# Held-back weight loads and a new product order in the opening stage of an 8-core hybrid encoder step

**Profile.** One profiled execution on the slowest core, in us unless ns is written; L12 is line 12 of the kernel. 1 busy time (PEld: TensorE's weight loads), 2 busy tenths in 40 slices (PEclk: granted clock), 3 DMA queues, 4 the chain that ended last, 5 costly groups with the idle time before them and its releaser, 6 DMA issues.

```text
span 536.9 us, 10959 instructions; the slowest of 8 cores (529.3 to 536.9 us)
## 1 busy us (share of the span) xinstructions
PE 521.8 (97%) x4402; PEld 500.6 (93%) x4402; DVE 403.2 (75%) x745; ACT 318.1 (59%) x558; POOL 48.4 (9%) x82
## 2 busy tenths in 40 slices
PE   7999999898999999999999999988999999999997
PEld 6978877798999999999999999977999999999997
DVE  3779788668777777777555557998869999998773
ACT  6855456666544454445444456886557777777540
POOL 2224445012000000000001110000020000000000
PEclk9999999999999999999999999998999999999999
DMA  8986543215876665655665576401766888788860
GB/s 228 309 235 164 193 147 116 73 64 184 256 231 190 195 180 178 193 190 177 193 190 175 178 261 226 155 12 41 238 194 203 301 275 271 251 254 242 271 201 18
DMA packets 29890, 102.75 MB, mean 191 GB/s; under 512 B 3440, under 2 KB 5488, under 8 KB 29696
## 3 DMA queue, kind: packets, MB, share of 16 engines
q1 hardware_dynamic: 28512, 98.77, 58.8%
q10 hardware_dynamic: 1328, 3.29, 1.7%
HBM read 100.81 MB, written 1.46 MB: 190 GB/s over the span
## 4 chain that ended last, share of the span: by engine, by line
PE 90%; DVE 5%; DMA 2%; ACT 2%; issue 1%; SPq 0%; DVEq 0%; ACTq 0%
PE ps L345 81%; PE ps L499 5%; DMA x<-x_d 2%; DVE sco L1176 1%; DVE wlo L915 1%; PE ps L435 1%; PE ps L487 1%; DVE xs L946 1%; DVE sco L1186 1%; PE ps L570 0%; PE ps L616 0%; DVE ptl L1191 0%; PE ps L596 0%; PE ps L439 0%; DVE xhl L920 0%
## 5 line engine op out<-in xcount | busy, mean ns | idle before, releaser
L915 DVE TENSOR_TENSOR wlo<-raw,whi 128x1024 fp32r<-128x1024 f32 x176 | 215.6, 1230 | 73.2 <-ACT whi L681 72.8
L345 PE MATMUL ps<-xhl,whi 128*128 128x256 f32 (+3 forms) x1440 | 249.8, 305 | 2.7 <-DVE xhl L920 0.8
L681 ACT ACTIVATE whi<-raw 128x1024 fp32r<-128x1024 f32 x176 | 184.8, 1054 | 103.4 <-PE ps L345 101.9
L345 PEld LDWEIGHTS ps<-xhl,whi 128*128 128x128 f32 x1440 | 208.8, 189 | 7.8 <-issue 2.1
L345 PE MATMUL ps<-xhl,wlo 128*128 128x160 f32 (+3 forms) x928 | 171.8, 264 | 0.0
L345 PEld LDWEIGHTS ps<-xhl,wlo 128*128 128x128 f32 x928 | 146.6, 190 | 0.0
L345 PE MATMUL ps<-hid,whi 128*128 128x256 f32 (+1 forms) x528 | 108.1, 303 | 0.0
L345 PE MATMUL ps<-hid,wlo 128*128 128x256 f32 (+1 forms) x352 | 91.3, 259 | 0.0
L345 PEld LDWEIGHTS ps<-hid,whi 128*128 128x128 f32 x528 | 87.3, 190 | 0.0
L345 PEld LDWEIGHTS ps<-hid,wlo 128*128 128x128 f32 x352 | 66.8, 190 | 0.0
L499 PE MATMUL ps<-xs,dw 128*32 128x256 f32 (+1 forms) x512 | 29.3, 380 | 1.5 <-DVE xs L946 1.1
(11 more groups left out here) (165 smaller groups left out, 500.1 us busy)
## 6 DMA issues: line engine op xcount, KB each, us to landing
raw<-w_d SPq DMA_DIRECT2D x176, 512.0 KB, 4.6
dw<-dw_d SPq DMA_DIRECT2D x8, 512.0 KB, 6.0
bias<-bias_d ACTq DMA_DIRECT2D x1, 2048.0 KB, 9.0
x<-x_d SPq DMA_DIRECT2D x4, 286.0 KB, 7.2
y_d<-x SPq DMA_DIRECT2D x8, 80.0 KB, 3.4
sbias<-sbias_d ACTq DMA_DIRECT2D x1, 320.0 KB, 4.1
conv_d<-st SPq DMA_DIRECT2D x1, 240.0 KB, 2.1
small<-small_d SPq DMA_DIRECT2D x1, 209.0 KB, 9.3
```

What stands on the lines that cost most here:

```text
L345: return nc.tensor.matmul(o, w[:, wc], src, start=start, stop=stop)
L681: nc.scalar.activation(whi[wslot(n)][:], raw[n % RAW][:], ACT.Copy).then_inc(w_hi, 1)
L915: nc.vector.tensor_tensor(wlo[wslot(n)][:], raw[n % RAW][:], f(whi[wslot(n)][:]), ALU.subtract).then_inc(w_lo, 1)
```

**Starting point.**

| | us |
|---|---|
| median of 3 runs | 537.52 (537.19 to 539.48) |
| the profiled execution | 538.75 |
| its span, slowest core (core 6) | 536.9 |
| its spans, all cores | 529.3 to 536.9 |
| TensorE matmul busy in the span | 521.8 (97%) |
| VectorE busy | 403.2 (75%) |
| ScalarE busy | 318.1 (59%) |
| GpSimd busy | 48.4 (9%) |

**Computes.**

```python
hp = rms_norm(xp, g_mix[0])              # x * rsqrt(mean(x*x) + eps) * g
u = hp @ w_pw1[0] + b_pw1[0]             # 1024 -> 2 * 1024
a, gate = jnp.split(u, 2, axis=-1)
g = a * jax.nn.sigmoid(gate)
c = depthwise_conv(g, w_dw[0], width=31) + b_dw[0]
```

**Change tried.** SyncE issues the weight loads behind the first only when the first has landed. The first gate tile has its own order of products (`first`), in which low products are mixed in between the high ones. GpSimd squares input pair 1 itself and also adds pair 2 to its sums, so that TensorE sums one pair fewer. The second tile's split (`hi(1)`) now stands ahead of ScalarE's squares of pairs 2 and 3, and the mean's matmuls stand inside the second tile, between its high and low weight products.

```diff
--- before.py
+++ after.py
@@ -37,13 +37,18 @@
 N_OF = (NE, NT, NK, NQ)
 
 
-POOL_SUMS = (1, 3, 3, 3)
+POOL_SUMS = (2, 3, 3, 3)
 
 
 def sums_done(e):
 
     return sum(POOL_SUMS[:e + 1])
 
+
+
+def squares_done(e, j):
+
+    return 4 * e + j + 1 - (j > 0 or e > 0)
 
 
 C_G = {"mix0": 0, "ffn0": 8, "mix1": 16, "ffn1": 24}
@@ -62,7 +67,6 @@
 LAG = 4
 PRODUCTS = ((0, 0), (0, 1), (1, 0))
 SIZE = {2: P, 3: TS}
-FILL = {2: 3, 4: 1, 6: 1}
 
 
 def ffn_order(l):
@@ -256,6 +260,7 @@
         xh_ready, xl_ready, sq_ready, ss_ready, rs_ready = (sem(n) for n in (
             "xh_ready", "xl_ready", "sq_ready", "ss_ready", "rs_ready"))
         x_part, y_part, q_sum, y_ready = (sem(n) for n in ("x_part", "y_part", "q_sum", "y_ready"))
+        own_sq = sem("own_sq")
         g_ready, half_out = sem("g_ready"), sem("half_out")
         xs_dve, xs_act, xs_pool, dw_in = sem("xs_dve"), sem("xs_act"), sem("xs_pool"), [sem(f"dw_in{i}") for i in range(2)]
         sig_ready, sig_masked, gx_ready, gx_whole = (sem(n) for n in ("sig_ready", "sig_masked", "gx_ready", "gx_whole"))
@@ -344,7 +349,7 @@
             def product(o, w, wc, src, start=False, stop=False):
                 return nc.tensor.matmul(o, w[:, wc], src, start=start, stop=stop)
 
-            def proj(tag, c0, n, hi, lo, fresh=None):
+            def proj(tag, c0, n, hi, lo, fresh=None, between=None):
 
                 m = N_AT[tag]
                 b = take(tag)
@@ -354,12 +359,12 @@
                 pe.wait_ge(w_hi, m + 1)
                 for k in range(KD):
                     if fresh:
-                        if tag == ("g", 0) and k in FILL:
-                            spin(FILL[k])
                         pe.wait_ge(fresh[0], fresh[2] + k + 1)
                     product(o, wh, cols[k], hi[:, k, c0:c0 + n], start=(k == 0))
                     if not fresh:
                         product(o, wh, cols[k], lo[:, k, c0:c0 + n])
+                if between:
+                    between()
                 pe.wait_ge(w_lo, m + 1)
                 for k in range(KD):
                     ins = product(o, wl, cols[k], hi[:, k, c0:c0 + n], stop=(not fresh and k == KD - 1))
@@ -367,6 +372,38 @@
                     for k in range(KD):
                         pe.wait_ge(fresh[1], fresh[2] + k + 1)
                         ins = product(o, wh, cols[k], lo[:, k, c0:c0 + n], stop=(k == KD - 1))
+                ins.then_inc(t_full, 1)
+
+            def first():
+
+                b = take(("g", 0))
+                o = ps[:, b, 0:NE]
+                cols = [slice(P * k, P * (k + 1)) for k in range(KD)]
+
+                def high(k):
+                    pe.wait_ge(xh_ready, k + 1)
+                    product(o, whi[0], cols[k], xh[:, k, 0:NE], start=(k == 0))
+
+                def low(k):
+                    pe.wait_ge(xl_ready, k + 1)
+                    return product(o, whi[0], cols[k], xl[:, k, 0:NE], stop=(k == KD - 1))
+
+                pe.wait_ge(w_hi, 1)
+                for k in range(2):
+                    high(k)
+                    low(k)
+                high(2)
+                spin(3)
+                pe.wait_ge(w_lo, 1)
+                for k in range(3):
+                    product(o, wlo[0], cols[k], xh[:, k, 0:NE])
+                for k in range(3, KD):
+                    high(k)
+                    product(o, wlo[0], cols[k], xh[:, k, 0:NE])
+                    if k > 3:
+                        low(k - 2)
+                for k in (KD - 2, KD - 1):
+                    ins = low(k)
                 ins.then_inc(t_full, 1)
 
             def proj_fresh(tags, n, hi, lo, hi_ready, lo_ready):
@@ -434,7 +471,7 @@
                 for z in range(2):
                     ins = nc.tensor.matmul(ps[:, b, 0:w], ones_d[:], ssum[:, z, 0:w], start=(z == 0), stop=(z == 1 and POOL_SUMS[e] == 3))
                 for j in range(1 + POOL_SUMS[e], 4):
-                    pe.wait_ge(sq_ready, 4 * e + j + 1)
+                    pe.wait_ge(sq_ready, squares_done(e, j))
                     for z in range(2):
                         ins = nc.tensor.matmul(ps[:, b, 0:w], ones_d[:], sq[:, j, z, 0:w], start=False, stop=(j == 3 and z == 1))
                 ins.then_inc(t_full, 1)
@@ -505,10 +542,12 @@
 
             for c in range(KD):
                 if c == 0:
-                    norm(0, ("g", 0), 0, NE)
+                    first()
+                    b = take(("mean", 0))
+                    proj(("a", 0), 0, NE, xh, xl, between=lambda: mean(0, b))
                 else:
                     proj(("g", c), 0, NE, xh, xl)
-                proj(("a", c), 0, NE, xh, xl)
+                    proj(("a", c), 0, NE, xh, xl)
                 if c:
                     taps(c - 1)
                 if c == 2:
@@ -649,14 +688,15 @@
             load(0)
             for j in range(1, 4):
                 sp.dma_start(x0[:, 2 * j:2 * j + 2, :], x_d[:, 2 * j:2 * j + 2, :]).then_inc(x_in[j], 16)
-            load(1)
-            sp.dma_start(small[:, C_MASK:], small_d[:, C_MASK:]).then_inc(rest_in, 16)
-            for n in range(2, NW):
+            sp.wait_ge(w_in[0], 16)
+            for n in range(1, NW):
                 if TAGS[n] == ("G", 0, 0):
 
                     sp.wait_ge(st_copied, KD)
                     sp.dma_start(conv_d, st[:]).then_inc(out_done, 16)
                 load(n)
+                if n == 2:
+                    sp.dma_start(small[:, C_MASK:], small_d[:, C_MASK:]).then_inc(rest_in, 16)
                 if n in (4, 7):
                     k = (n - 4) // 3
                     sp.dma_start(dw[k][:].rearrange("p g u m -> p (g u m)"), dw_d[k]).then_inc(dw_in[k], 16)
@@ -717,9 +757,10 @@
                 if k == 1:
                     nc.scalar.activation(sq[:, 0, :, 0:NE], x_pair(0, 0), ACT.Square).then_inc(sq_ready, 1)
                     hi(0)
-            for j in range(1, 4):
+            hi(1)
+            for j in (2, 3):
                 nc.scalar.activation(sq[:, j, :, 0:NE], x_pair(0, j), ACT.Square).then_inc(sq_ready, 1)
-            for n in range(1, AHEAD - 1):
+            for n in range(2, AHEAD - 1):
                 hi(n)
             factors(0)
             nc.scalar.preload_act_table_set("sigmoid_and_others")
@@ -1241,13 +1282,16 @@
                 if e:
                     full(pool, ("mean", e - 1))
                 for j in range(1, 1 + POOL_SUMS[e]):
-                    pool.wait_ge(sq_ready, 4 * e + j + 1)
+                    pool.wait_ge(sq_ready, squares_done(e, j))
+                    if e == 0 and j == 1:
+                        pool.wait_ge(own_sq, 1)
                     if j > 1:
                         pool.wait_ge(ss_ready, (sums_done(e - 1) if e else 0) + j - 1)
                     a = sq[:, 0, :, 0:n] if j == 1 else ssum[:, :, 0:n]
                     nc.gpsimd.tensor_tensor(ssum[:, :, 0:n], a, sq[:, j, :, 0:n], ALU.add).then_inc(ss_ready, 1)
 
-            pool.wait_ge(consts, 8)
+            pool.wait_ge(x_in[1], 16)
+            nc.gpsimd.tensor_tensor(sq[:, 1, :, 0:NE], x_pair(0, 1), x_pair(0, 1), ALU.mult).then_inc(own_sq, 1)
             squares(0)
             pool.wait_ge(rest_in, 16)
```

**Effect.** About level: a run takes 0.47% more time than it did.

The changed kernel took 541.22 us (median of 22 runs), the kernel before 539.30 us (22 runs beside them). The means, without one outlier of 578.36 us in the kernel before, are 541.74 and 539.19 us; their ratio is 1.0047, with a 95% interval of 1.0027 to 1.0067, or 2.5 us. The profiled execution took 541.32 us, with spans of 532.9 to 539.5 us (mean 535.8) against 529.3 to 536.9 us (mean 533.8) before. TensorE's and ScalarE's busy time hardly moved; GpSimd's rose from 48.4 to 52.1 us and VectorE's from 403.2 to 405.2 us.

What follows compares the result with a forecast made beforehand. The prediction had TensorE carry the opening's chain of waits, with little in hand over VectorE, whose gx chain would let only about 1.1 us through: 537.5 - 1.1 = 536.4 us, range 534.9 to 537.8.

Steps and rivals of the forecast that it cites:

- VectorE's chain, not TensorE, sets the second tap block: Opening, gx to second tap block: VectorE's shift copies set its start, so only about 1.1 us reaches the end.
- TensorE would reach the second tap block 2.4 to 3 us earlier: Opening, TensorE: earlier input scaling, a shorter mean and low products in input gaps bring it forward 2.4 to 3 us.
- the input would be scaled by 10.5 us: Opening, ScalarE: first split and six scalings of 0.48 us end about 10.5 us instead of 11.96, 1.4 us earlier.
- the mean would end near 16.2 us and gx start 1.1 us earlier: Opening: mean ends near 16.2 us instead of 17.39; gx 0.5 to 1.5 us earlier, likeliest 1.1.
- The two savings that it names: Opening, TensorE: last input scaling 1.4 us earlier, and one pair's matmuls fewer in the mean, 0.96 us.
- The way to a slower result that the forecast named: Opening: held loads land the fourth tile 1 to 2 us later, delaying factors and gx; 538.5 us, chance of slower 0.07.
- TensorE's forecast lead: Opening: TensorE ready for the second tap block 2.4 to 3 us earlier, then waiting there for most of it.

**Why the prediction was wrong.**

**The main cause.** The forecast was 1.1 us less time; the kernel took 0.47% longer, 2.5 us. The change makes the mean of squares wait for the second weight tile, twice: ScalarE splits that tile before it squares pairs 2 and 3, and the mean's matmuls stand behind the tile's 16 high-part products. The mean ends 1.5 us later (18.91 instead of 17.40 us in the mean over the cores), gx starts 1.14 us later, and the second tap block, which follows gx by 16.07 to 16.08 us on all eight cores, starts 1.11 us later. The runs that show it give the mean span of four cores against the same four cores in the kernel before on the same chip. With these two moves undone in the changed kernel the loss was gone: +0.02 us (-1.05 to +1.18) on one chip, -0.32 us (-1.22 to +0.58) on another. With the moves in and the held loads undone the kernel was 1.75 us slower (0.65 to 2.89), with them in and GpSimd's jobs undone 2.28 us (1.52 to 2.97).

Two things stay open. Put alone into the kernel before, the moves brought gx 1.5 us later, to 22.82 us, but the time could not be told from zero (+0.68 us, -1.07 to +2.74). And the stage times are of one execution each: on the second chip, with the moves undone, gx came at 22.42 us on the four compared cores, as late as in the changed kernel, and the time was not longer. That undoing the moves takes the loss away is shown; that the loss comes through gx alone, microsecond by microsecond, is not.

**That VectorE's chain, not TensorE, sets the second tap block: right.** From gx to that block it took 16.07 to 16.08 us on all eight cores of the changed kernel, and 16.06 or 16.07 us on seven of eight before. TensorE waited 1.86 to 1.95 us there, where it had waited 0.33 to 1.01 us.

**That TensorE would reach the second tap block 2.4 to 3 us earlier: wrong.** It was ready for the block at 36.58 us in the mean over the cores, against 36.91 us before: 0.33 us earlier, and on core 6 0.12 us later. The gap grew by 1.44 us, and only 0.33 us of that is a lead; the other 1.11 us is the block's later start.

**That the input would be scaled by 10.5 us: a third of it came.** The last scaling ended at 11.33 us against 11.78, 0.45 us earlier and not 1.4, because the later input pairs were still waited for (0.56 us on core 6) and the first weight tile came no earlier (7.83 against 7.68 us split).

**That the mean would end near 16.2 us and gx start 1.1 us earlier: this is the step that failed.** The forecast gives no working for 16.2 us. The two savings that it names, 1.4 us on the input and 0.96 us on the sum, would give 15.0 us; no term is there for where the mean now stands in the queues. The shorter sum was real (2.2 us instead of 3.05 us on core 6). But both ScalarE's squares and TensorE's sum now stood behind a tile whose load had just been held back. The split began on core 6 at 13.52 us after 1.91 us of waiting for the DMA, where before ScalarE had finished all squares by 13.67 us. The mean ended at 18.91 us in the mean over the cores, and gx came 1.14 us later instead of 1.1 us earlier.

**The way to a slower result that the forecast named was not the one.** It had the held loads delaying the fourth tile, and its split the factors. That split was 1.7 us later on core 6 but 0.34 us later in the mean over the cores, and on all eight cores of the changed kernel the mean ended 0.4 to 1.8 us after it, so that the mean set the factors. With the loads held in the kernel before gx started at 21.17 us (21.30 before) and no change of the time could be measured (+0.35 us, -0.73 to +1.49). What the hold adds shows only together with the order, in which the mean waits for the second tile: with the loads issued at once in the changed kernel that tile was split 0.7 us earlier, and the mean ended at 18.36 instead of 18.91 us. In the changed kernel without GpSimd's jobs one core waited 4.30 us for that tile and started gx at 26.95 us; with squares and mean ahead of the tile a core whose tile landed at 14.38 us had its mean begun at 13.15 us.

**What came on top: the clock.** Behind the new gap, the granted clock fell to 1.2 GHz during the second tap block on three of eight cores, 1.7 us each (5.35 instead of 3.66 us for the block). That is 0.63 us in the mean over the cores, and with the late gx it makes 1.74 us at the third tap block. Over all profiled kernels 6 of 18 cores with a gap of 1.9 us or more before that block had this fall, and none of 62 with a shorter one; with the gap filled by idle products none of eight had it. (Eight of the 62 took 3.73 to 3.91 us for the block, at the end of a stretch in which the granted clock was 0.81; that is a different thing.) Of the remaining 0.3 us of the mean span nothing is shown to come from the change: the attention stage had a fall on six cores after and on three before, and the stretch from the next projections to the start of the FFN's second product took 147.3 to 150.4 us from core to core, 148.5 us in the mean in both kernels.

**GpSimd's work is a second cost, hidden here.** With GpSimd squaring and adding at the same time, VectorE needed 3.8 to 4.7 us for six low parts of the input in the changed kernel and 5.0 to 5.8 us with the moves undone; without it 2.65 to 3.0 us. The last low part ended at 13.70 us in the changed kernel, against 12.34 us before, although the input was scaled earlier; that this is where TensorE's forecast lead went is likely and not shown. While the mean waits for the second tile this costs little: taking GpSimd's jobs away did not bring gx back (23.56 us, with one core at 26.95 us in it). With the moves undone it holds the first tile: the mean starts at 15.0 us with GpSimd's jobs and at 13.5 us without. The page "SBUF — State Buffer" of the Trainium skill, section "Who interferes with whom", says that a VectorE instruction with two inputs in SBUF contends with a GpSimd instruction that reads SBUF. By that rule these low parts (x and its high part, both in SBUF) would slow down, and the trace agrees: with the moves undone six of them took 5.84 us, 0.97 us each, while GpSimd worked, against 0.44 to 0.50 us each without it.

**What to carry to other kernels.**

Before an operation is moved behind another in an in-order queue, ask what that other one waits for, and follow the moved result to its last reader: here a sum that TensorE could do in either place fed the chain that set the next stage. Where another engine sets the start of a block, bringing TensorE forward only makes its gap longer, and the gap can be paid for twice: here on three of eight cores, by the fall of the clock. Free time on GpSimd is not free if VectorE works on two SBUF operands at that moment.

**What I had not expected of the hardware.**

A gap of 1.9 to 2.0 us, between a tile of dense products and a block of small ones, was followed by a fall of the granted clock to 1.2 GHz in that block on 6 of 18 cores, and on the other 12 the same gap did nothing.

On the chips of the experiments the granted clock stood at 0.81, neither of the two levels, for 6 to 16 us on 34 of 64 cores, beginning while TensorE was busy without a gap. It came on pairs of cores at nearly the same time (2 and 3, 4 and 5, 6 and 7). No run here shows what sets it off.

Which of VectorE and GpSimd pays differs from case to case. Beside the low parts of the input GpSimd's addition of 572 columns took 1.4 to 1.7 us, against 1.43 us alone, and each low part up to 0.97 us instead of 0.47. Where VectorE split a weight tile at the same time, the addition took 1.8 to 2.8 us, and the split mostly 1.23 us, as alone.
